# A streaming conv encoder on one core: weights rounded three blocks ahead, and the input projection's weight sums made by accumulating DMAs

**Trace summary.** One profiled execution on the slowest core, in us unless ns is written; L12 is line 12 of the kernel. 1 busy time (PEld: TensorE's weight loads), 2 busy tenths in 40 slices (PEclk: granted clock), 3 DMA queues, 4 the chain that ended last, 5 costly groups with the idle time before them and its releaser, 6 DMA issues.

```text
span 1654.2 us, 25872 instructions
## 1 busy us (share of the span) xinstructions
PE 1432.5 (87%) x10658; PEld 1392.4 (84%) x10658; DVE 1110.7 (67%) x1625; ACT 526.6 (32%) x854; POOL 69.9 (4%) x85
## 2 busy tenths in 40 slices
PE   4669889887888786889959999999999999999997
PEld 3669889877777776889858898999999989899997
DVE  5667888977686524434677766777676676766875
ACT  6542322233333313233543232322323223232322
POOL 2000000000000000321110000000000000000001
PEclk9999999999999888999989999999999999999999
DMA  5332322233433332422223131212212122131212
GB/s 146 89 97 82 89 63 72 70 92 92 124 91 100 127 105 93 136 84 82 63 76 90 47 95 52 77 49 72 85 52 86 49 71 79 57 86 55 58 64 110
DMA packets 205772, 136.81 MB, mean 83 GB/s; under 512 B 7453, under 2 KB 198167, under 8 KB 205655
## 3 DMA queue, kind: packets, MB, share of 16 engines
q1 hardware_dynamic: 202828, 126.03, 25.6%
q10 hardware_dynamic: 2827, 9.13, 1.7%
HBM read 121.59 MB, written 13.55 MB: 82 GB/s over the span
## 4 chain that ended last, share of the span: by engine, by line
PE 46%; DVE 25%; DMA 14%; issue 7%; ACT 6%; SPq 1%; POOL 0%; ACTq 0%; DVEq 0%
DVE cv L1308 6%; DMA w_raw<-in_w_in 5%; PE BC L380 5%; PE BC L382 5%; PE BC L381 5%; PE BA L380 5%; PE BA L381 4%; PE BA L382 4%; PE BB L380 4%; DVE w_lo L1133 4%; PE BB L381 4%; PE BB L382 4%; DVE stg L1143 3%; ACT w_hi L752 3%; DMA w_raw<-in_w_up 2%
## 5 line engine op out<-in xcount | busy, mean ns | idle before, releaser
L1133 DVE TENSOR_TENSOR w_lo<-w_raw,w_hi 128x512 fp32r<-128x512 f32 x221 | 157.8, 714 | 385.8 <-ACT w_hi L752 385.5
L380 PE MATMUL BA<-hb,w_hi 128*128 128x272 f32 x812 | 241.1, 297 | 41.5 <-ACT ss_w L836 14.2
L752 ACT ACTIVATE w_hi<-w_raw 128x512 fp32r<-128x512 f32 x221 | 139.2, 630 | 424.1 <-DMA w_raw<-in_w_in 110.1
L380 PE MATMUL BB<-hb,w_hi 128*128 128x272 f32 x788 | 233.9, 297 | 43.8 <-ACT ss_f L836 17.5
L381 PE MATMUL BA<-hb,w_hi 128*128 128x272 f32 x812 | 237.3, 292 | 0.0
L382 PE MATMUL BA<-hb,w_lo 128*128 128x272 f32 x812 | 237.1, 292 | 0.0
L381 PE MATMUL BB<-hb,w_hi 128*128 128x272 f32 x788 | 229.9, 292 | 0.0
L382 PE MATMUL BB<-hb,w_lo 128*128 128x272 f32 x788 | 229.5, 291 | 0.0
L380 PE MATMUL BC<-hb,w_hi 128*128 128x272 f32 x640 | 193.4, 302 | 38.7 <-ACT ss_w L827 31.6
L380 PEld LDWEIGHTS BA<-hb,w_hi 128*128 128x128 f32 x812 | 156.8, 193 | 47.4 <-ACT ss_w L836 15.9
L752 ACT ACTIVATE w_hi<-stg 128x512 fp32r<-128x512 f32 x172 | 106.4, 627 | 277.6 <-PE BA L382 97.7
(11 more groups left out here) (306 smaller groups left out, 3156.4 us busy)
## 6 DMA issues: line engine op xcount, KB each, us to landing
stg<-in_w_up SPq DMA_DIRECT2D x92, 256.0 KB, 3.2
stg<-in_w_in SPq DMA_DIRECT2D x80, 256.0 KB, 3.2
w_raw<-in_w_up SPq DMA_DIRECT2D x69, 256.0 KB, 2.9
w_raw<-in_w_in SPq DMA_DIRECT2D x60, 256.0 KB, 3.5
w_raw<-in_w_down SPq DMA_DIRECT2D x44, 256.0 KB, 2.7
gate_spill<-t_out ACTq DMA_DIRECT2D x16, 544.0 KB, 4.4
gates<-gate_spill SPq DMA_DIRECT2D x16, 544.0 KB, 3.7
w_raw<-in_w_o SPq DMA_DIRECT2D x32, 256.0 KB, 2.9
```

Of the source, the lines that this page charges most:

```text
L380: pe.matmul(dst, w_hi[:, w, at:at + P], hi, start=first, stop=False, skip_group_check=True)
L752: act.activation(w_hi[:, n % RING, :], src, ACT.Copy).then_inc(whi, 1)
L1133: dve.tensor_tensor(out, full, high.bitcast(F32), ALU.subtract).then_inc(done, 1)
```

**Starting point.**

| | us |
|---|---|
| median of 3 runs (1655.99 to 1658.91) | 1657.02 |
| the profiled execution | 1656.32 |
| its span | 1654.2 |
| PE busy | 1432.5 (87%) |
| PEld busy | 1392.4 (84%) |
| DVE busy | 1110.7 (67%) |
| ACT busy | 526.6 (32%) |
| POOL busy | 69.9 (4%) |

**Task.**

```python
h = rms_norm(x, norm1_g)
z = h @ w_in            # 1024 x 4608: A value, A gate, B gates, B value, merge gates
u = a_val * sigmoid(a_gate);  u = silu(layer_norm(conv31(u) + b));  y_a = u @ w_a_out
v = b_gate * conv3(c_gate * b_val);                                 y_b = v @ w_b_out
x = x + (g_a * y_a + g_b * y_b) @ w_o
h = rms_norm(x, norm2_g);  f_gate, f_val = split(h @ w_up)          # 1024 x 5632
x = x + (silu(conv3(f_gate)) * f_val) @ w_down
y = rms_norm(x, final_g)
```

**Change tried.** LOOK becomes 3. ACT's and DVE's slots are otherwise in the same order, so every `hi`, `lo` and DVE weight sum moves one slot later; `hi(3)` and `lo(3)` leave the start and the last block's calls are added at the end.

In jobs 0 to 19 the weight sums leave DVE. POOL issues four accumulating DMAs a job (`weight_sums(j)` on POOL): S1 += a second quarter of w_in and S3 += another, both straight from HBM; then, after S1's has landed, S2 += S1, and after that S4 += S2, both from SBUF to SBUF. S3's first load is another quarter than before, so that its sum has two terms from HBM. `hi` of such a block waits for the DMA's semaphore `sum_in` in place of `wsum`. Job 0's four are issued after the roots of tiles 0 to 4, job 1's after the roots of the other tiles, those of jobs 2 to 19 after the wait for `x_turned` and the fills. The F jobs keep DVE's sums.

SP's order in a job becomes: block 0, first terms S1, S2, S4 of the next job, block 5, first term S3, block 6. TAPS now gives a count for each slot: job 3 gets 4 taps, jobs 4, 5 and 12 to 17 get 9, jobs 6 to 9 get 7, jobs 10 and 11 get 8, job 18 gets 4; slots 5 and 6 get few or none. At the start x's fifth tile and block 0 are loaded ahead of the first terms, ACT squares all of tiles 0 to 4 before it copies the parameters, and PE turns the first column block of x before the parameters. The scratch for DMA descriptors grows from 1024 to 2048 bytes.

```diff
@@ -10,7 +10,7 @@
 
 P = 128
 RING = 5
-LOOK = 4
+LOOK = 3
 
 
 def streaming_encoder(nc: bass.Bass, ins, outs):
@@
+        sum_in = [sem(f"sum_in{s}") for s in range(4)]
@@ -534,8 +535,9 @@
                 last.then_inc(rb_row, 1)
 
             pe.wait_ge(const, 4)
+            turn_x(0, 0)
             turn_params()
-            for k in range(KD):
+            for k in range(1, KD):
                 turn_x(0, k)
             job(0, [None] * 3 + [lambda k=k: turn_x(1, k) for k in range(4)])
             job(1, [lambda k=k: turn_x(1, k) for k in range(4, KD)])
@@ -747,7 +749,10 @@
                     src = w_raw[:, n % RING, :]
                 else:
                     j, s = SUMMED[n]
-                    act.wait_ge(wsum, 4 * j + SUM_NO[s])
+                    if j < J_F:
+                        act.wait_ge(sum_in[s], 16 * (j + 1))
+                    else:
+                        act.wait_ge(wsum, 4 * (j - J_F) + SUM_NO[s])
                     src = stg[:, s, :]
                 act.activation(w_hi[:, n % RING, :], src, ACT.Copy).then_inc(whi, 1)
 
@@ -881,14 +886,11 @@
                 act.activation(qb_hi[k][:, :], bv[:, k, :], ACT.Copy).then_inc(qb_hid, 1)
 
             act.wait_ge(const, 3)
-            square_rows(0)
-            square_rows(1)
+            for t in range(5):
+                square_rows(t)
             act.wait_ge(params_turned, 1)
             act.activation(cols[:, :], BS[:, 0, 0:NC], ACT.Copy).then_inc(cols_done, 1)
             act.wait_ge(cols_done, 1)
-            square_rows(2)
-            square_rows(3)
-            square_rows(4)
             hi(0)
             evac(0, 0)
             evac(0, 1)
@@ -912,7 +914,6 @@
             square_rows(7)
             blocks_t_hi(3)
             square_rows(8)
-            hi(3)
             square_rows(9)
 
 
@@ -1107,6 +1108,7 @@
                     silu(KF - 1)
                 elif b == 2:
                     ffn_hi(KF - 1)
+            hi(N_END - 1)
 
             def square_out(t):
                 rows = OT[t][2]
@@ -1124,8 +1126,15 @@
             for t in range(4, NT):
                 square_out(t)
 
-        TAPS = {4: 9, 5: 9, 6: 6, 7: 6, 8: 6, 9: 6, 10: 8, 11: 8, 12: 10, 13: 10, 14: 10, 15: 9, 16: 9, 17: 9, 18: 9}
-        assert sum(TAPS.values()) == KA * TAPS_A
+
+        TAPS = {3: (0, 0, 1, 1, 1, 1, 0), 10: (1, 1, 2, 2, 1, 1, 0), 11: (1, 1, 2, 2, 1, 1, 0)}
+        for j in (4, 5, 12, 13, 14, 15, 16, 17, 18):
+            TAPS[j] = (1, 2, 2, 2, 1, 1, 0)
+        for j in (6, 7, 8, 9):
+            TAPS[j] = (2, 1, 1, 2, 1, 0, 0)
+        TAPS[18] = (1, 1, 1, 1, 0, 0, 0)
+        TAPS[6] = (1, 2, 1, 2, 1, 0, 0)
+        assert sum(sum(t) for t in TAPS.values()) == KA * TAPS_A, sum(sum(t) for t in TAPS.values())
 
         @block.vector
         def _(dve):
@@ -1139,12 +1148,12 @@
                     dve.wait_ge(base_in[a], 16 * (j + 1))
                     dve.wait_ge(base_in[b], 16 * (j + 1))
                     if a != S1:
-                        dve.wait_ge(wsum, 4 * j + SUM_NO[a] - 1)
+                        dve.wait_ge(wsum, 4 * (j - J_F) + SUM_NO[a] - 1)
                     dve.tensor_tensor(stg[:, a, :], stg[:, a, :], stg[:, b, :], ALU.add).then_inc(wsum, 1)
 
             def lo(n):
 
-                if n + 1 in SUMMED:
+                if n + 1 in SUMMED and n + 1 >= BASE[J_F]:
                     weight_sums(*SUMMED[n + 1])
                 if n >= N_END:
                     return
@@ -1332,13 +1341,11 @@
             blocks_t_lo(3)
             normalise(6)
             normalise(7)
-            lo(3)
 
             for j in range(J_F):
                 kind, f, ps = JOBS[j]
                 for s in range(7):
                     b = BASE[j] + s
-                    quota = TAPS.get(j, 0) * (s + 1) // 7 - TAPS.get(j, 0) * s // 7
                     lo(b + LOOK)
                     before = JOBS[j - 1][0] if j else None
                     if s == 0 and before == "A":
@@ -1359,7 +1366,7 @@
                             b_gate(j, 0, 1)
                     elif s == 6:
                         c11_sum(j)
-                    taps(quota)
+                    taps(TAPS[j][s] if j in TAPS else 0)
                     if b in (0, 1):
                         normalise(8 + b)
                     elif b in (6, 8, 10, 12):
@@ -1662,6 +1669,7 @@
                         value(KF - 1, 0)
                     elif (b, k) == (2, 3):
                         ffn_lo(KF - 1)
+            lo(N_END - 1)
 
             def final_norm(t):
                 rows = OT[t][2]
@@ -1700,14 +1708,34 @@
                 pool.wait_ge(ms_done, n + t + 1)
                 pool.tensor_tensor(rs[0:rows, t:t + 1], ms[0:rows, t:t + 1], half[0:rows, 0:1], ALU.pow).then_inc(rs_done, 1)
 
+            def weight_sums(j):
+
+                c2 = job_cols(j)[1]
+                pool.wait_ge(base_in[S1], 16 * (j + 1))
+                pool.dma_start(stg[:, S1, :].rearrange("p (k c) -> p k c", k=KJ), w_in_cols[:, :, 1, c2:c2 + P],
+                               accum_op=ALU.add).then_inc(sum_in[S1], 16)
+                pool.wait_ge(base_in[S3], 16 * (j + 1))
+                pool.dma_start(stg[:, S3, :].rearrange("p (k c) -> p k c", k=KJ), w_in_cols[:, :, 0, c2:c2 + P],
+                               accum_op=ALU.add).then_inc(sum_in[S3], 16)
+                pool.wait_ge(base_in[S2], 16 * (j + 1))
+                pool.wait_ge(sum_in[S1], 16 * (j + 1))
+                pool.dma_start(stg[:, S2, :], stg[:, S1, :], accum_op=ALU.add).then_inc(sum_in[S2], 16)
+                pool.wait_ge(base_in[S4], 16 * (j + 1))
+                pool.wait_ge(sum_in[S2], 16 * (j + 1))
+                pool.dma_start(stg[:, S4, :], stg[:, S2, :], accum_op=ALU.add).then_inc(sum_in[S4], 16)
+
             for t in range(5):
                 root_of_rows(t, XT[t][2], 0)
+            weight_sums(0)
             for t in range(5, NX):
                 root_of_rows(t, XT[t][2], 0)
+            weight_sums(1)
             pool.wait_ge(x_turned, 2 * KD)
             for c in range(1, KA):
                 pool.memset(u_in[c][:, 0:HA], 0.0).then_inc(const, 1)
             pool.memset(bw_in[:, 0:H], 0.0).then_inc(const, 1)
+            for j in range(2, J_F):
+                weight_sums(j)
 
             def root_of_means(use, n):
                 pool.wait_ge(m_done, use)
@@ -1748,11 +1776,13 @@
                 else:
                     sp.dma_start(x_tile[t][0:rows, :], x_rows[g][r:r + rows, :]).then_inc(x_in[t], 16)
 
-            def first_terms(j):
+            def first_terms(j, which):
 
                 src = w_in_cols if j < J_F else w_up_cols
                 c1, c2 = job_cols(j)
-                for s, t, c, last in ((S1, 1, c2, 3), (S2, 0, c1, 4), (S4, 1, c1, 4), (S3, 0, c2, 5)):
+                for s in which:
+                    t, c, last = {S1: (0 if j < J_F else 1, c2, 3), S2: (0, c1, 4), S4: (1, c1, 4),
+                                  S3: (0, c1 if j < J_F else c2, 5)}[s]
                     if j == J_F:
                         sp.wait_ge(used, N_P2)
                     elif j:
@@ -1766,9 +1796,15 @@
                 c1, c2 = job_cols(j)
                 if j:
                     plain_weights(BASE[j], src[:, :, 0, c1:c1 + P])
-                if j + 1 < len(JOBS) and j + 1 != J_F:
-                    first_terms(j + 1)
-                plain_weights(BASE[j] + 5, src[:, :, 1, c1:c1 + P])
+                more = j + 1 < len(JOBS) and j + 1 != J_F
+                if j == 0:
+                    plain_weights(BASE[j] + 5, src[:, :, 1, c1:c1 + P])
+                if more:
+                    first_terms(j + 1, (S1, S2, S4))
+                if j:
+                    plain_weights(BASE[j] + 5, src[:, :, 1, c1:c1 + P])
+                if more:
+                    first_terms(j + 1, (S3,))
                 plain_weights(BASE[j] + 6, src[:, :, 1, c2:c2 + P])
 
             def plain_weights(n, src):
@@ -1796,9 +1832,9 @@
 
             for t in range(4):
                 x_load(t)
-            first_terms(0)
             x_load(4)
             plain_weights(0, w_in_cols[:, :, 0, job_cols(0)[0]:job_cols(0)[0] + P])
+            first_terms(0, (S1, S3, S2, S4))
             for t in range(5, NX):
                 x_load(t)
             for j in range(J_F):
@@ -1827,7 +1863,7 @@
             for i in range(3, 4 * KD):
                 wo_weights(i)
                 if i == 5:
-                    first_terms(J_F)
+                    first_terms(J_F, (S1, S3, S2, S4))
                 elif i == 12:
                     sp.wait_ge(rows_ab, 2)
                     for s, group in enumerate(("p", "s")):
@@ -1875,7 +1911,7 @@
     from concourse.bass_utils import run_bass_kernel_spmd
 
 
-    nc = bacc.Bacc("TRN2", target_bir_lowering=False, num_devices=1, dynamic_dma_scratch_size=1024)
+    nc = bacc.Bacc("TRN2", target_bir_lowering=False, num_devices=1, dynamic_dma_scratch_size=2048)
```

**Outcome.** The kernel now needs 9.4% less time.

The changed kernel takes 1501.86 us (median of 4 runs, 1499.99 to 1502.43), beside 1656.51 us (1654.09 to 1658.91) for the kernel before: a ratio of 0.9064, with a 95% interval of 0.9049 to 0.908. The profiled execution's span is 1500.3 us, against 1654.2.

A forecast was written before the change was run, and what follows sets the result against it. PE's standing still, then running at a lower clock, ahead of 890 us was the bound. Gains of 50 + 24 + 15 + 4 + 2 = 95 us gave 1562 us; 8-in-10 range 1525 to 1628.

The forecast's parts named there:

- LOOK 3 and SP's order: Jobs 4 to 19: loads asked for 3.0 us later, most of ACT's 86 us wait goes; shorter lead costs nothing.
- Four accumulating DMAs a job: POOL's DMA chain: a job can't be shorter than 6.2 + 2T, 17.2 us, under PE's 21.0.
- T: Time from POOL's turn to an accumulate's landing: taken as 5.5 us, ends 3.2 and 12; binds from 7.4.
- Rival A: DMA chain binds, T 8 to 10 us as POOL's issue waits behind DVE; 1606 us, chance 0.18.
- Jobs 4 to 19: 82 us above the floor of 336; 50 gained, 32 left, 2 us a job.
- P1, P2 and behind: P1, P2, merge, first F jobs: 3 to 6 us a product from LOOK 3, 24 us in all.
- The F jobs: 890 to 1625 us: five rows of PE's waits sum to 31.3 us, 15 of them gained.
- Jobs 0 to 3: 28 to 123 us: 8 us gained for `hi` without waits, 4 given back for the DMA chain; 4 gained.
- D: More goes: jobs 4 to 19 at 21.5 us, three quarters of other waits gone; gain 126, 1531 us, chance 0.11.
- B: Slower than before: DMA chain with T beyond 11; 1690 us at T = 12, chance 0.08.
- E: No effect: ACT's waits move to other places at the same length; 1657 us, chance 0.03.
- C: DVE binds: taps in slots 0 to 3 delay sums past PE, 4 us a job above floor; 1594 us, chance 0.12.

The follow-up runs named there:

- the ladder: Parts added in turn to the kernel before: LOOK -106, SP's order -27, taps -15, start -1, DMAs -6 us (1502); two further steps reach 1474.

**Why the prediction was right and wrong.**

**What bounds the kernel**: right for jobs 4 to 19, wrong for the rest. That "the time to be had lies ahead of 890 us" fails: 46 us came from behind it, where PE was already 96% busy at a clock of 1.00.

**LOOK 3 and SP's order**: L827 is gone, as said. The loss on the other side, `lo` ahead of `c11_sum` in slot 6, I had only as "slot 6's `c11_sum` has next to nothing ahead of it", which held only because the sums left DVE. Alone, LOOK gained nothing in jobs 4 to 19. The price of three blocks of lead was put "at nothing". PE's rows bear that out as far as they go: the six rows in the kernel after name no weight. But late loads weren't free: DVE stood 72.9 us for `hi` in the kernel with the DMAs in jobs 4 to 19 only, and 21 us went when taps stood ahead of that wait. ACT's wait for `w_raw` was to fall under 30 us, and this sign failed. It is 68.3; with VectorE's sums, where the loads land in 3.9 us and not in 5.5, it is 36.7.

**Four accumulating DMAs a job**: T was put at 5.5. From S2's turn to S4's it is 5.6 to 6.2 us (7.4 once), and S4 takes only 3.3 to its landing; these terms make 16 us for the 17.2 of the sum. The sum left out the slot between the `hi` of blocks 3 and 4, and still the chain held PE little in full jobs: ACT's waits for it are 8.8 us. The sign "landing in under 7.4 us" holds for all but S1's accumulate, 9 of whose 20 took 7.5 to 9.5. The Trainium skill, "DMA: Bandwidth & Descriptors", section "Anatomy of one DMA — SWDGE (gpsimd) path", would give 2.6 us for a plain DMA of 256 KB; the accumulate from HBM took 5.6 here and the one inside SBUF 4.5. The bound from the 512 KB rows was the better one.

Rival A's ground was that DVE's long two-input steps hold POOL's issue. Of that nothing is seen. S4's 20 issues, duration in ns as min/median/max, and their landing:

```profile
L1725 POOL DMA_DIRECT2D stg<-stg x20: 854/863/879, 31.7 to 476.3; - x20
...
DMA to landing us min/median/max: 3.2/3.3/4.1
```

They spread by 25 ns, and 13 of them ran beside taps of 1379 ns. The 40 issues from HBM show a smaller effect of another kind: 36 took 1.29 to 1.33 us, and four took 1.56 to 1.70, and these four are those that ran beside a one-input `tensor_scalar` of DVE (L1167, L1313). One of them, with DVE's step:

```profile
116.89 1.70 POOL L1718 DMA_DIRECT2D stg<-in_w_in  x1 [7.19 <-DMA stg<-in_w_in]
...
116.94 0.86 DVE L1313 TENSOR_SCALAR cv<-u_in,cols 128x1118 f32<-128x1118 f32 x1
```

The Trainium skill, "SBUF — State Buffer", section "Who interferes with whom", counts `tensor_scalar` among the operations that can take the shared ports in a two-port mode and so block GpSimd, and says of a step with two SBUF inputs only that it contends with GpSimd's reads. The four issues agree with the first, at 0.24 to 0.4 us each. The prediction made of the second that an issue waits up to one tap; the section does not say so, and the taps here don't bear it out.

**Jobs 4 to 19**: 47 us for 50, which is in part luck, with a clock of 0.98 as asked; PE's waits fell to 28.6 (under the 40 that would have refuted it). A full job is 22.8 us (365.2 / 16). By the ladder the shares are LOOK nothing, SP's order 17, taps 15, DMAs 15. The prediction expected the gain above all from ACT's wait of 86 us, which fell by only 18, and it gave the taps' placing no gain at all. DVE's tight slots, left at 2 us a job, were most of what was left, and 21 of those 29 us went with one more change of place.

**P1, P2 and behind**: the step that failed is "there LOOK 3 gives a product of 3 to 6 us". I took the 57.2 us of ACT's waits for late landings, each to be shortened once. They were turns of a loop with a period: what each turn waited for had been caused by the turn before. SP's wait of 85.0 us for the merge was in the profile of before, and I hadn't read that engine's queue. 66 us, not 24, and the clock of the stretch rose with it (0.88 to 0.96).

**The F jobs**: the step that failed is "I take 15 of 31.3", in two ways. Not half of the waits went but all: PE's waits from 780 to 1469 us are one of 0.9 us. And 31.3 was not the whole loss: the stretch was 47 us above its floor of 5500 x 0.125 = 688. Between starts of matmuls the same waits hold 39.6 us, since each restart costs a few tenths more than its row, and matmuls at the lower clock 7.2. The way it came about is in ACT's and DVE's timelines of the kernel before:

```profile
989.95 0.63 ACT L752 ACTIVATE w_hi<-w_raw 128x512 fp32r<-128x512 f32 x1 [1.30 <-DMA w_raw<-in_w_down]
994.07 0.62 ACT L836 ACTIVATE ss_f<-BB 128x544 f32<-128x544 f32 x1 [3.48 <-DVE g_in L1515]
```

```profile
990.62 0.69 DVE L1133 TENSOR_TENSOR w_lo<-w_raw,w_hi 128x512 fp32r<-128x512 f32 x1 [2.24 <-ACT w_hi L752]
...
992.43 0.72 DVE L1198 TENSOR_TENSOR ss_f<-BC,ss_f 128x544 f32<-128x544 f32 x1
993.18 0.79 DVE L1515 TENSOR_TENSOR g_in<-ss_f,rb 128x416 f32<-128x416 f32 x2
```

ACT waits 1.30 us for the load, DVE 2.24 for `hi`, everything behind it on DVE is late by that, and the copy at 994.07 releases PE 1.57 us late. 2.24 us less on DVE is more than the 1.57 that PE waited. Every wait of PE in the stretch was at most 1.9 us, while LOOK 3 asks 3.0 us later: so all of it was covered, not half. LOOK alone leaves 695.9 and with SP's order 690.0, which is the 689.1 of the change within the cuts.

**Jobs 0 to 3**: -4 for +4. The chain and the late start of job 2's DMAs were each named; the gain ahead of them (6 us, 94.5 to 88.8 with SP's order alone) was nearly the 8 that I took, and the loss was 8 rather than 4.

**The rivals**: A didn't happen, and its price came out right when its condition was made (396 us for its 400). D ("more goes") was nearest, and even its 126 us fell short, since it took three quarters of the waits in the rows, the same two bases that were too small. B and E are out. C's mark is half met: PE does wait for the copy behind `c12_sum` (18.8 us), but DVE is 79% busy there (289.75 of 365.2), not over 90%: its order held PE, not its load.

**What to carry to other kernels.**

Where one engine waits often for DMAs, read the queue that issues them before pricing the wait: if the issue itself waits for work behind the waiting engine, it is a loop, and opening it (here by a swap in the queue or another lead) pays at every turn. A stage's gain is bounded by its time above its floor, not by the sum of the rows of waits; when each wait is shorter than the shift, count all of it. Work that waits for nothing (here taps) belongs ahead of the first operation of its slot that waits: it moved 21 us at the same busy time.

**What the hardware showed.**

Accumulating DMAs of 256 KB from POOL, median from issue to landing in the kernel after: from HBM, S1's 7.1 us and S3's 4.8 (5.6 for the two together); inside SBUF, S2's 5.3 and S4's 3.3 (4.5 together). S2's is issued 0.76 us behind S3's. With a pause between them it lands in 3.3 us as well (3.3 to 3.4 in 20). An issue takes 0.85 to 1.48 us of POOL, and up to 1.70 beside a `tensor_scalar` of VectorE.

Beside them plain loads in SP's queue land in 5.5 us, for 3.9 with the sums on VectorE, at a DMA share of 0.66 (0.33). The accumulates alone don't do that: with the same four a job and LOOK = 4 the plain loads take 3.4 us, at a share of 0.59. LOOK = 3 alone, with no accumulate, takes them from 3.5 to 4.1. What differs between LOOK 3 and 4 is when SP's loads go out; that the loads are slow because they now go out close together was not tested.

Moving 60 sums of 0.69 us off DVE this way was worth 15 us in 16 jobs; in jobs of half the rows, it cost 8.
